# Rotary half-rotation in a hybrid decoder block: four DMAs inside SBUF per chunk in place of a permutation matmul

## What was changed

TensorE's ROT step and its matrix `rm` are gone. A new step SWP, on SyncE, comes after each QK step: it waits for the eviction of the chunk, and for VectorE to be done with the chunk two before, and issues four DMAs from qf to a second pair of buffers qs, each with 32 partitions of 512 fp32 values, so that the two halves of each head trade places. VectorE waits for the four (64 on a semaphore) and multiplies in place in qs from SBUF, where it read PSUM before. ROT stays in the plan as VectorE's step, without a PSUM bank. To make room for the second buffer, `go` has one buffer in place of two, so VectorE writes it only when TensorE has transposed the tile before.

```diff
--- before.py
+++ after.py
@@ -116,7 +116,8 @@
             yield
         if s == 0:
             chunk("QK", HALO, 4)
-            chunk("ROT", HALO, 4)
+            pl.add("SWP", HALO, 4)
+            pl.add("ROT", HALO, 4)
             chunk("V", HALO, 0)
             for g in range(4):
                 chunk("HP", HALO, g)
@@ -127,19 +128,21 @@
             chunk("V", s, 2)
             yield
         chunk("QK", s, 4)
+        pl.add("SWP", s, 4)
         if s > 0:
             chunk("V", s, 3)
         yield
-        chunk("ROT", s, 4)
+        pl.add("ROT", s, 4)
         yield
 
     def a2(s):
         for c in range(4):
             chunk("QK", s, c)
+            pl.add("SWP", s, c)
             if c > 0:
-                chunk("ROT", s, c - 1)
+                pl.add("ROT", s, c - 1)
             yield ("pf" if (s == 0 and c == 1) else None)
-        chunk("ROT", s, 3)
+        pl.add("ROT", s, 3)
         yield
         chunk("PU", s, 0)
         pl.add("PF", s, 0)
@@ -269,7 +272,7 @@
     cos_d = din("cosT", [128, 128 + T])
     sin_d = din("sinT", [128, 128 + T])
     msk_d = din("masks", [128, 512])
-    idr_d = din("idr", [128, 256])
+    idr_d = din("idr", [128, 128])
     out_c = nc.dram_tensor("out_c", [T, D], F32, kind="ExternalOutput").ap()
 
     pl = make_plan()
@@ -296,14 +299,13 @@
         fg = sb("fg", [128, D], F32)
         msk = sb("msk", [128, 512], BF16)
         idb = sb("idb", [128, 128], BF16)
-        rm = sb("rm", [128, 128], F32)
         esink = sb("esink", [128, 8], F32)
         psc = sb("psc", [128, 4], F32)
         xa = [sb(f"xa{i}", [128, D], F32) for i in range(2)]
         xs = [sb(f"xs{i}", [128, D], BF16) for i in range(2)]
         hT = [sb(f"hT{i}", [128, 8, W], BF16) for i in range(2)]
         qf = [sb("qkf", [128, W], F32)]
-        tf = sb("t2", [128, W], F32)
+        qs = [sb("t2", [128, W], F32), sb("t21", [128, W], F32)]
         cs = sb("cs", [128, W], F32)
         sn = sb("sn", [128, W], F32)
         qT = sb("qT", [128, 4, W], BF16)
@@ -311,7 +313,7 @@
         vA = sb("vA", [128, 9, 2, 65], BF16)
         sz = sb("sz", [128, 512], F32)
         PT = [sb(f"PT{i}", [128, 2, 4, 128], BF16) for i in range(2)]
-        go = [sb(f"go{i}", [128, 512], BF16) for i in range(2)]
+        go = sb("go", [128, 512], BF16)
         goT = [sb(f"goT{i}", [128, 4, W], BF16) for i in range(2)]
         pu = sb("pu", [128, 16 + W], F32)
         pA = sb("pA", [128, 16 + W], F32)
@@ -345,7 +347,7 @@
             return ps[:, i * 512:(i + 2) * 512]
 
 
-        FREES = {"TR": "dve_hT", "V": "act_v", "QK": "act_qkf", "ROT": "dve_sin", "HP": "dve_hist", "PU": "act_pu",
+        FREES = {"TR": "dve_hT", "V": "act_v", "QK": "act_qkf", "HP": "dve_hist", "PU": "act_pu",
                  "PZ": "dve_spz", "PW": "dve_gp", "Z": "dve_sz", "S": "act_exp", "PV": "dve_go", "FT": "act_goT",
                  "G0": "act_g0", "G1": "act_g1", "BP": "dve_bp", "BA": "dve_ba", "O": "dve_res"}
 
@@ -397,9 +399,8 @@
             def _(e):
                 e.dma_start(out=xa[0][:, :], in_=x_h[:, :]).then_inc(sem("x0"), 16)
                 e.dma_start(out=cst[:, :], in_=cst_d[:, :]).then_inc(sem("cst"), 16)
-                e.dma_start(out=rm[:, :], in_=idr_d[:, 128:256]).then_inc(sem("rm"), 16)
-                e.dma_start(out=qf[0][:, 0:128], in_=idr_d[:, 0:128]).then_inc(sem("id"), 16)
-                e.dma_start(out=tf[:, 0:512], in_=msk_d[:, :]).then_inc(sem("msk"), 16)
+                e.dma_start(out=qf[0][:, 0:128], in_=idr_d[:, :]).then_inc(sem("id"), 16)
+                e.dma_start(out=qs[0][:, 0:512], in_=msk_d[:, :]).then_inc(sem("msk"), 16)
                 e.dma_start(out=csh, in_=cos_d[:, 0:128]).then_inc(sem("csh"), 16)
                 e.dma_start(out=snh, in_=sin_d[:, 0:128]).then_inc(sem("snh"), 16)
                 for st in pl.steps:
@@ -412,6 +413,17 @@
                             e.wait_ge(sem(f"out{i}"), 16 * nth_out(was))
                         r0 = s * W + st[2] * 128
                         e.dma_start(out=xbuf[i][:, :], in_=x_c[r0:r0 + 128, :]).then_inc(sem(f"x{i}"), 16)
+                    elif k == "SWP":
+                        n = 128 if s == HALO else W
+                        i = nth[st] % 2
+                        e.wait_ge(sem("act_qkf"), nth[st])
+                        if nth[st] > 2:
+                            e.wait_ge(sem("dve_rope"), nth[st] - 2)
+                        else:
+                            e.wait_ge(sem("dve_id"), 2)
+                        for p in range(0, 128, 32):
+                            r = p + 32 if p % 64 == 0 else p - 32
+                            e.dma_start(out=qs[i][p:p + 32, 0:n], in_=qf[i][r:r + 32, 0:n]).then_inc(sem(f"swap{i}"), 16)
                     elif k == "LT":
                         if s > 0:
                             e.wait_ge(sem("dve_rope"), nth[("ROT", s - 1, 3)])
@@ -554,15 +566,6 @@
                             fm_chunk(st, C_K, "kv", 128 if s == HALO else W).then_inc(sem("pe_qk"), 1)
                         else:
                             fm_chunk(st, C_Q + st[2] * 128, "q").then_inc(sem("pe_qk"), 1)
-                    elif k == "ROT":
-                        n = 128 if s == HALO else W
-                        i = nth[("QK",) + st[1:]] % 2
-                        if fresh(seen, "rm", 16):
-                            e.wait_ge(sem("rm"), 16)
-                        e.wait_ge(sem("act_qkf"), nth[("QK",) + st[1:]])
-                        bank_free(st)
-                        e.matmul(bank(bankof[st], n), lhsT=rm[:, :], rhs=qf[i][:, 0:n], start=True,
-                                 stop=True).then_inc(sem("pe_rot"), 1)
                     elif k == "HP":
                         fm_chunk(st, C_PU + st[2] * 128, "pu", 128).then_inc(sem("pe_hp"), 1)
                     elif k == "PU":
@@ -612,7 +615,7 @@
                         bank_free(st)
                         tp = bank_bf(bankof[st])
                         for c in range(4):
-                            mm = e.transpose(out=tp[:, c * 128:(c + 1) * 128], in_=go[t % 2][:, c * 128:(c + 1) * 128],
+                            mm = e.transpose(out=tp[:, c * 128:(c + 1) * 128], in_=go[:, c * 128:(c + 1) * 128],
                                              identity=idb[:, :])
                         mm.then_inc(sem("pe_goT"), 1)
                     elif k == "G0":
@@ -760,7 +763,7 @@
                 e.wait_ge(sem("id"), 16)
                 e.tensor_copy(out=idb[:, :], in_=qf[0][:, 0:128]).then_inc(sem("dve_id"), 1)
                 e.wait_ge(sem("msk"), 16)
-                e.tensor_copy(out=msk[:, :], in_=tf[:, 0:512]).then_inc(sem("dve_id"), 1)
+                e.tensor_copy(out=msk[:, :], in_=qs[0][:, 0:512]).then_inc(sem("dve_id"), 1)
                 e.wait_ge(sem("cst"), 16)
                 e.tensor_scalar(out=psc[:, :], in0=cst[:, CS_PSC:CS_PSC + 4], scalar1=0.5, scalar2=None,
                                 op0=ALU.mult).then_inc(sem("dve_psc"), 1)
@@ -788,12 +791,8 @@
                         elif st[2] == 4:
                             e.wait_ge(sem("cs"), 16 * (s + 1))
                             e.wait_ge(sem("sn"), 16 * (s + 1))
-                        e.wait_ge(sem("pe_rot"), nth[st])
-                        if nth[st] > 1:
-                            e.wait_ge(sem("dve_rope"), nth[st] - 1)
-                        else:
-                            e.wait_ge(sem("dve_id"), 2)
-                        e.tensor_tensor(out=tf[:, 0:n], in0=bank(bankof[st], n), in1=s_[:, 0:n],
+                        e.wait_ge(sem(f"swap{i}"), 64 * ((nth[st] + 1) // 2 if i else nth[st] // 2))
+                        e.tensor_tensor(out=qs[i][:, 0:n], in0=qs[i][:, 0:n], in1=s_[:, 0:n],
                                         op=ALU.mult).then_inc(sem("dve_sin"), 1)
                         e.tensor_tensor(out=qf[i][:, 0:n], in0=qf[i][:, 0:n], in1=c_[:, 0:n],
                                         op=ALU.mult).then_inc(sem("dve_cos"), 1)
@@ -806,7 +805,7 @@
                                 e.wait_ge(sem("pe_s"), nth[("S", s - 1, 3, 1)])
                         e.wait_ge(sem("dve_sin"), nth[st])
                         e.wait_ge(sem("dve_cos"), nth[st])
-                        e.tensor_tensor(out=dst, in0=qf[i][:, 0:n], in1=tf[:, 0:n],
+                        e.tensor_tensor(out=dst, in0=qf[i][:, 0:n], in1=qs[i][:, 0:n],
                                         op=ALU.add).then_inc(sem("dve_rope"), 1)
                     elif k == "HP":
                         e.wait_ge(sem("pe_hp"), nth[st])
@@ -874,9 +873,9 @@
                         z4 = sz[:, :].rearrange("p (g j d) -> p g j d", g=2, j=4)
                         e.tensor_tensor(out=z4, in0=z4, in1=rb, op=ALU.mult).then_inc(sem("dve_szr"), 1)
                         e.wait_ge(sem("dve_szr"), nth[st])
-                        if nth[st] > 2:
-                            e.wait_ge(sem("pe_goT"), nth[st] - 2)
```

(5 more changed lines are left out.)

## The computation

```python
def apply_rope(t, cos, sin):
    """t: (B,S,H,hd), rotate-half convention over the full head dimension."""
    t1, t2 = jnp.split(t, 2, axis=-1)
    return jnp.concatenate([t1 * cos - t2 * sin, t2 * cos + t1 * sin], axis=-1)
...
    for l in range(DEPTH):
        h = rms_norm(x, norm_gain[l])
        proj = h @ w_in[l]
        pool_u, pool_z, q, k, v, attn_z, gate_logits = jnp.split(proj, SPLIT_POINTS, axis=-1)
        pooled = causal_multiscale_pool(pool_u)
        pooled = jnp.einsum('bsgc,gcd->bsgd', pooled, pool_w[l]).reshape(B, S, POOL_WIDTH) * pool_scale[l]
        pool_branch = (pooled * jax.nn.silu(pool_z)) @ w_branch_pool[l]
        q = apply_rope(q.reshape(B, S, N_Q_HEADS, HEAD_DIM), cos, sin)
        k = apply_rope(k.reshape(B, S, N_KV_HEADS, HEAD_DIM), cos, sin)
        v = v.reshape(B, S, N_KV_HEADS, HEAD_DIM)
        o = sliding_window_gqa_with_sinks(q, k, v, attn_sinks[l])
        attn_branch = (o * jax.nn.silu(attn_z)) @ w_branch_attn[l]
        gates = jax.nn.sigmoid(gate_logits).reshape(B, S, N_BRANCHES, D_MODEL)
        merged = gates[:, :, 0] * pool_branch + gates[:, :, 1] * attn_branch
        x = x + merged @ w_out[l]
    return rms_norm(x, final_gain)
```

## Where the time went without the edit

| | before |
|---|---|
| time, median of 3 runs | 506.14 us (504.29 to 506.6) |
| the profiled execution: its time, span of the slowest core | 504.13 us, 502.4 us |
| mean granted TensorE clock, cores 0 to 7 | 0.963 to 0.973 |
| PE busy | 429.8 us (86%), 2322 matmuls |
| DVE, ACT, POOL busy | 246.7 us (49%), 176.8 us (35%), 141.9 us (28%) |
| PE's share of the chain that ended last | 66% (DMA 11%, DVE 7%, issue 6%, POOL 5%, ACT 4%) |
| rotation matmuls (L564) | 22.2 us busy, 42 records |
| DMA moved | 42.59 MB, mean 85 GB/s |

### Its profile

One profiled execution on the slowest core, in us unless ns is written; L12 is line 12 of the kernel. 1 busy time (PEld: TensorE's weight loads), 2 busy tenths in 40 slices (PEclk: granted clock), 3 DMA queues, 4 the chain that ended last, 5 costly groups with the idle time before them and its releaser, 6 DMA issues.

```text
span 502.4 us, 7294 instructions; the slowest of 8 cores (494.4 to 502.4 us)
## 1 busy us (share of the span) xinstructions
PE 429.8 (86%) x2322; PEld 198.9 (40%) x2322; DVE 246.7 (49%) x351; ACT 176.8 (35%) x283; POOL 141.9 (28%) x202
## 2 busy tenths in 40 slices
PE   0096789879999998999999989999999888999750
PEld 0082244334444444443444445434444433444320
DVE  1041565857465644665666534673445545332232
ACT  2530644422374424233374225133424321312110
POOL 5200342431224422221346131122341612322121
PEclk9997889989999999999999999999999998999895
DMA  8999389999004000342050001430000004400042
GB/s 158 241 240 194 60 152 182 162 169 165 12 13 155 2 0 2 125 169 84 1 157 12 2 0 43 167 126 0 3 1 0 1 22 168 147 2 0 1 146 104
DMA packets 18773, 42.59 MB, mean 85 GB/s; under 512 B 1328, under 2 KB 7088, under 8 KB 18736
## 3 DMA queue, kind: packets, MB, share of 16 engines
q0 software_dynamic: 11824, 21.63, 22.1%
q1 hardware_dynamic: 6912, 20.49, 13.1%
HBM read 46.97 MB, written 8.39 MB: 110 GB/s over the span
## 4 chain that ended last, share of the span: by engine, by line
PE 66%; DMA 11%; DVE 7%; issue 6%; POOL 5%; ACT 4%; DVEq 0%; ACTq 0%; POOLq 0%; SPq 0%
PE ps L522 37%; DMA sb_w_in<-w_in_l 8%; PE ps L655 7%; PE ps L630 5%; PE ps L641 5%; PE ps L534 4%; PE ps L590 3%; PE ps L564 3%; DMA sb_ro<-x_c 1%; PE ps L606 1%; DMA out_c<-sb_ro 1%; POOL sb_pA L476 1%; DVE sb_ro L896 1%; POOL sb_mT L492 1%; DVE sb_sz L875 1%
## 5 line engine op out<-in xcount | busy, mean ns | idle before, releaser
L522 PE MATMUL ps<-sb_hT,sb_w_in 128*128 128x512 bf16 (+1 forms) x968 | 225.2, 383 | 3.6 <-DMA sb_w_in<-w_in_l 3.6
L522 PEld LDWEIGHTS ps<-sb_hT,sb_w_in 128*128 128x128 bf16 x968 | 93.3, 101 | 117.2 <-issue 24.3
L492 POOL TENSOR_TENSOR sb_mT<-sb_sg 128x512 bf16<-128x512 f32 x32 | 42.3, 1323 | 140.8 <-DVE sb_sg L889 140.8
L655 PE MATMUL ps<-sb_w_out,sb_mT 128*128 128x512 bf16 x256 | 61.9, 394 | 8.2 <-DVE sb_ro L896 4.3
L885 DVE SCALAR_TENSOR_TENSOR sb_sg<-sb_sg,ps 128x512 f32<-128x512 f32 x32 | 21.9, 684 | 50.0 <-PE ps L630 50.0
L740 ACT ACTIVATE sb_sg<-ps 128x512 f32<-128x512 f32 x32 | 19.1, 596 | 75.1 <-POOL sb_mT L492 61.6
L534 PE MATMUL ps<-sb_w_in,sb_hT 128*128 128x128 bf16 (+1 forms) x264 | 40.9, 301 | 4.2 <-DVE sb_hT L778 4.0
L859 DVE TENSOR_TENSOR sb_PT<-sb_PT,sb_msk 128x1024 bf16<-128x1024 bf16 x32 | 26.5, 827 | 34.5 <-ACT sb_PT L726 34.4
L753 ACT ACTIVATE sb_sg<-sb_ro 128x1024 bf16<-128x1024 f32 x16 | 16.9, 1057 | 70.3 <-DVE sb_ro L896 70.3
L655 PEld LDWEIGHTS ps<-sb_w_out,sb_mT 128*128 128x128 bf16 x256 | 25.1, 101 | 39.6 <-issue 15.7
L726 ACT ACTIVATE sb_PT<-ps 128x1024 bf16<-128x1024 f32 x32 | 32.7, 1020 | 13.2 <-PE ps L590 13.0
(11 more groups left out here) (71 smaller groups left out, 434.9 us busy)
## 6 DMA issues: line engine op xcount, KB each, us to landing
sb_ro<-x_c SPq DMA_DIRECT2D x20, 512.0 KB, 3.5
out_c<-sb_ro POOLq DMA_DIRECT2D x16, 512.0 KB, 3.0
sb_xa<-x_c SPq DMA_DIRECT2D x12, 512.0 KB, 7.0
sb_w_in<-w_in_l POOLq DMA_DIRECT2D x4, 1024.0 KB, 43.1
sb_w_in<-w_in_l POOLq DMA_DIRECT2D x2, 2048.0 KB, 38.8
sb_w_out<-w_out_l POOLq DMA_DIRECT2D x1, 2048.0 KB, 55.2
sb_cs<-cosT SPq DMA_DIRECT2D x4, 256.0 KB, 2.8
sb_sn<-sinT SPq DMA_DIRECT2D x4, 256.0 KB, 3.3
```

Source lines behind the costliest of these rows:

```text
L492: e.tensor_tensor(out=mT[:, st[2], :], in0=sg0[:, :], in1=sg1[:, :], op=ALU.add).then_inc(sem("pool_m"), 1)
L522: mm = e.matmul(bank(bankof[st], n), lhsT=w_in[:, kc, c0:c0 + 128], rhs=hT[s % 2][:, kc, 0:n], start=(kc == 0), stop=(kc == 7))
L655: mm = e.matmul(bank(y + half), lhsT=mT[:, kc, t * 128:(t + 1) * 128], rhs=w_out[:, kc, half * 512:(half + 1) * 512], start=(kc == 0), sto ...
```

## Expected

TensorE was taken to bound the kernel, with q-chunk evictions already waiting for ropes in a loop the change lengthens. 4 + 3 x 1.3 - 3 x 0.9, about 5 us over 506.14, gave 510 us after allowing some absorption; range 499 to 520.

## Timing with the edit

Run time went up by 10.5%.

| | before | after |
|---|---|---|
| time, median of 4 runs | 505.22 us (502.11 to 506.6) | 557.7 us (556.56 to 558.34) |
| ratio after to before | | 1.1046, interval 1.0988 to 1.1103 |
| span of the slowest core in the profiled execution | 502.4 us | 554.8 us |
| mean granted TensorE clock, cores 0 to 7 | 0.963 to 0.973 | 0.899 to 0.908 |

The change makes the kernel 10.5% slower, 52 us, where I had forecast 5.

The account below looks back on a forecast made before the run.

Parts of the forecast that it names:

- The swap takes 3.9 us: Eviction to VectorE's first rope step: four SyncE issues 0.47 us apart, 1.4 us, then landing some 2.5 us later.
- 4 us more in stage 0: Stage 0, under the weight loads: the change was taken to add 4 us.
- the rotation of k is saved in full: The rotation of k on TensorE was taken as fully saved, 0.9 us a stage.
- 1.3 us more at each later transition: Stages 1 to 3: last rope and pooled tensor end later, moving the PW matmul; four rotations' 3.6 us gone, 1.3 added.
- If nothing else limited, 489 us: Whole kernel: twenty rotations off TensorE free 17 us, so about 489 us if nothing else limited.
- 0.85 us saved per rotation: TensorE at the q chunks: 2.58 us between chunks around a rotation against 1.73 without one.
- the other side of my forecast: Four transfers overlap, landing 2.5 us after eviction; loop unchanged, half of 17 us arrives: 497 us; chance of faster 0.22.

Follow-up runs that it names:

- two forms: Changed kernel without transfers, VectorE multiplying the unswapped chunk: sine product written into qT, 506.32 us; or to the second buffer, as before the change, 501.43 us.

## Review

### Why the prediction was wrong

The prediction had the right side and a tenth of the size: 5 us slower against 52.

**The main cause.** The kernel loses its 52 us by the hand-over from ScalarE's eviction to VectorE, and by what stands behind it on the in-order engines. Each of the 21 chunks now goes from its eviction to VectorE over four transfers whose cost hardly depends on their size: 0.6 us each to issue, one after the other on SyncE, and 2.0 us to land. From the end of the eviction to VectorE that is 4.1 us where the DMA queues are quiet and up to 9.2 us while weights load, against 1.9 us over TensorE (k of stage 2). Two waits come of it. In stages 0 and 1 it is VectorE's wait for the swap: with the same number of transfers issued but nobody waiting for them the kernel took 527.0 us in place of 557.7, and on core 1 the 28.2 us lost up to the first PW matmul of stage 1 (pooling's matmul, the first that needs what VectorE makes behind its last rope) were gone, while nearly all that was lost in stages 2 and 3 stayed. There it is SyncE's order: the residual load stands behind the swap issues, VectorE's residual add waits for the load, ScalarE's square and next eviction for the add, and TensorE for a free bank. TensorE idles 59.8 us more on core 1. With the transfers left out altogether the kernel took 506.3 and 501.4 us in two forms, against about 504 before. With 2 KB transfers in place of 64 KB it still took 558.8: the swaps' bytes cost nothing.

**"The swap takes 3.9 us."** Right in stage 2, where it took 4.07. I had the make-up wrong, 0.47 us between issues where 0.6 were measured, and a landing of 2.5 where it was 2.0. It failed in stages 0 and 1: 8.1 us for the halo and 9.2 for k, while weights moved.

**"4 us more in stage 0, and the rotation of k is saved in full."** This is the step that failed most. Up to the first PW matmul of stage 0, 19.4 us were lost on core 1, and 8.8 more up to that of stage 1. I followed only the last rope of a stage. I left out that VectorE stands still in front of every swap, that of k and of the halo too (42.6 us in stage 0 on the slowest core), with the pooling history and attention's work behind it: TensorE has holes of 7.19 us behind the halo's swap and 6.80 us at the transposes of `go` behind that of k. With the swaps issued and nobody waiting, these two stretches lost nothing.

**SyncE's order, which the sum did not have.** The x loads of stage 1 went out at 55 us in place of 24 to 28, behind swaps that wait for evictions, and ScalarE's squares of those tiles held up the evictions: a hole of 15.0 us on TensorE. It costs only together with the waits for swaps. Where nobody waited for a swap, a hole of 13.3 us of the same kind left the first PW matmul at 66.9 us (67.1 before). Putting these loads first gave back 6.2 us at that point and 4.5 of the 52 us in the time. In stages 2 and 3 the chain that ended last has 20.2 us of residual loads behind swap issues, and 4.9 us of swaps; before, it had no load there. But moving them ahead of the swaps, or the swaps to ScalarE (557.6 us), gave nothing there, because the swap's own wait then takes over.

**1.3 us more at each later transition, less 0.9 for k.** The prediction gives each of stages 1 to 3 a net 0.4 us. Measured on core 1: 8.8, 9.6 and 10.5 us. A loop of in-order engines was shifted, not one rope: residual load on SyncE, residual add on VectorE, square and eviction on ScalarE, swap issues on SyncE, rope on VectorE, once per output tile.

**"If nothing else limited, 489 us", and 0.85 us saved per rotation.** With neither rotation nor transfer the kernel took 506.3 us, and 501.4 with VectorE's steps exactly as before, within 1% of before both times. TensorE is done with its q chunks sooner, then waits 4.6 to 5.1 us in stage 2 for VectorE's ropes and what is behind them. The granted clock falls to a mean of 0.55 in those 5 us, and the next chunk takes 3.61 us in place of 1.89. So the rotations filled time in which TensorE had to wait for VectorE anyway, and kept its clock a little higher (0.96 to 0.97 with them, 0.94 to 0.96 without). That makes the other side of my forecast, 497 us by transfers that overlap, unlikely too, though no run tried it.

**The clock, not in the sum.** The mean granted clock fell from about 0.97 to 0.90. The matmuls other than rotations took 407.6 us before and 421.0 after on core 1, 13.4 us of the loss. Behind idle stretches the rows show the lower of the two levels, 1.2 in place of 2.4 GHz: a granted clock of 0.50 and 3.57 us for a chunk right behind an idle stretch of 4.90. The Trainium skill, page "TensorE: Matmul & The Clock Gate", section "Part 1: The HAM clock gate (the "warmup" mystery)", says that the slow level is the default and that activity releases it; the traces here agree. These 13.4 us don't come from the transfers as such: without any, in the slower of the two forms, the same matmuls took 12.1 us more than before.

What stays open: how the 31 us of waiting split into issuing, landing and the weight loads' traffic; no run changed the number of transfers in a chunk or moved the weights. Each of the two kernels without transfers rests on one run, so a gain of 1% from the freed matmuls is not excluded.

### What to carry to other kernels

Before work is moved from a busy engine to transfers, price the whole trip from producer to consumer (here 4 us at best, 9 under load, against 1.9) and count who is stopped behind the waiting step on every in-order engine, the issuing one included. A swap of 64 KB cost hardly more than one of 2 KB, so by these figures splitting one hand-over into four pays the issue four times and gains little; no run here tried fewer. And first test the ceiling: a kernel with the work simply left out shows whether freeing the busy engine gains anything.

### What the runs showed of the hardware

- Four issues in a row took 2.41 us on SyncE and 2.40 on ScalarE, 0.6 us each, against 0.47 us from one load to the next at the start of the kernel before. A swap of 2 KB landed in 1.7 us, one of 64 KB in 2.0.
- The same kind of transfer, 16 KB in the halo, landed in 5.9 us (median, core 4) while the weights were loading, and in 9.5 us (core 1) when four x loads of 512 KB had been issued just ahead of it on the same engine. Even a small transfer waits behind others' traffic.
- Leaving the 21 fp32 rotations out lowered the mean granted clock on core 1 from 0.963 to 0.936 and 0.945 in the two forms, and the other matmuls of that core took 12.1 and 3.1 us longer.
